# Eight-core hybrid encoder layer: temporaries of odd head pairs, order of weight slots and held-back loads in the first tile

## The edit

In the first tile the odd pairs of heads use other temporaries: `FT2` lies in the residual tile, and `HB2` in the bf16 view of the FFN temporaries `t32b`. In the first tile, the weights of the h and r stages take any free slot: those of `w_in` groups 0 to 5 of all eight (`W0`), the later ones of the six of WR and WB (`W1`), and they are issued in one order (`load_order`). `wo` loads of the first tile follow one another from `wb3` on. The second tile's first load into WH waits for `wb1` of the first tile, its first into another pool for `wo3`; these, like all `gates`, order the issue and are no waits for data. The residual loads are gated one by one on `wb0` to `wb3`, the first up load on `wo3` (before `wo1`), the embedding and its projection on `wug5` (before `wo2`). `w_b` is read as fp32 in one tile only (before: two), and then from the scratch. The bias of the gating unit is staged in `acc`, not in `t32b`.

```diff
--- before.py
+++ after.py
@@ -53,11 +53,24 @@
 
 
 class Pool:
-    def __init__(self, name, tens, excl):
+    def __init__(self, name, tens, excl, bufs=None):
         self.tens = tens
-        self.bufs = [Buf(f"{name}{i}", excl) for i in range(len(tens))]
-        self.free = [(0.0, i) for i in range(len(tens))]
+        self.bufs = bufs or [[Buf(f"{name}{i}", excl)] for i in range(len(tens))]
+        self.own = [(0.0, i) for i in range(len(tens))]
         self.excl = excl
+
+    def best(self):
+        return min(self.own) + (self,) if self.own else None
+
+
+class Union:
+    def __init__(self, parts):
+        self.parts = parts
+        self.excl = parts[0].excl
+
+    def best(self):
+        c = [(p.best(), n) for n, p in enumerate(self.parts) if p.own]
+        return min(c, key=lambda x: (x[0][0], x[1]))[0] if c else None
 
 
 class VT:
@@ -78,6 +91,10 @@
 
     @property
     def buf(self):
+        return self.pool.bufs[self.i][0]
+
+    @property
+    def allbufs(self):
         return self.pool.bufs[self.i]
 
 
@@ -145,8 +162,8 @@
 
     def _emit(self, op):
         eng = op.eng
-        reads = [b.buf if type(b) is VT else b for b in op.ins]
-        writes = [b.buf if type(b) is VT else b for b in op.outs]
+        reads = [c for b in op.ins for c in (b.allbufs if type(b) is VT else (b,))]
+        writes = [c for b in op.outs for c in (b.allbufs if type(b) is VT else (b,))]
         waits = sorted(self._waits(eng, reads, writes), key=lambda w: self.ends[id(w[0]), w[1]])
         inner = waits.pop() if waits and eng in ("act", "dve", "pool") and op.dsem is None else None
         for sem, val in waits:
...
                             break
-                        m = min(f)[0] + LAT
+                        m = f[0] + LAT
                         if m > rt:
                             rt = m
                     if not ok:
@@ -312,8 +329,9 @@
                 cost += 1.3
                 cur = op.tset
             for v in op.alloc:
-                f = min(v.pool.free)
-                v.pool.free.remove(f)
+                f = v.pool.best()
+                v.pool = f[2]
+                v.pool.own.remove(f[:2])
                 v.i = f[1]
             free[e] = st + cost
             if op.dsem is not None:
...
@@ -436,6 +454,9 @@
         ACCY, ACCS = Buf("accy"), Buf("accs")
         lnt = sb("lnt", [128, 2, TT], F32)
         LRS, LNM = Buf("lrs"), Buf("lnm")
+        tb16 = t32b[:].rearrange("p a t -> p (a t)").bitcast(BF16).rearrange("p (a t) -> p a t", t=TT)
+        FT2 = [[(resid[:, 4 * s_ + k_, :], R[4 * s_ + k_]) for k_ in range(4)] for s_ in range(2)]
+        HB2 = [[(tb16[:, 5 * s_ + k_, :], Buf(f"hc{s_}_{k_}")) for k_ in range(5)] for s_ in range(2)]
         gs = sb("gs", [128, 2, TT + 2], F32)
         GS = Rot([(gs[:, i, :], Buf(f"gs{i}")) for i in range(2)])
         cy = sb("cy", [128, FC, 2], F32)
@@ -474,6 +495,8 @@
         WH = Pool("wsh", wsl[:NSLOT_H], False)
         WR = Pool("wsr", wsl[NSLOT_H:NSLOT_H + NSLOT_R], False)
         WB = Pool("wsb", wsl[NSLOT_H + NSLOT_R:], False)
+        W0 = Union([WH, WR, WB])
+        W1 = Union([WR, WB])
         nsl = {id(w): i for i, w in enumerate(wsl)}
 
         def ps(name, shape, dt):
@@ -499,11 +522,19 @@
         gates = {}
 
         def wload(pool, key, src, cols, tile, after=()):
+            first = tile == 0 and pool is not WB
+            if first:
+                grp = 0 if key[:4] in ("win0", "win1", "win2", "win3", "win4", "win5") else 1
+                pool = W1 if grp else W0
             v = VT(pool)
-            chain = (prev_load[id(pool)],) if id(pool) in prev_load else ()
-            st = 0 if key[:4] in ("win2", "win3", "win4", "win5") or key[:2] == "wo" else (
-                1 if key[:4] in ("win6", "wug0", "wug1") or key[:2] in ("wa", "wb", "wu", "wp") and key[:3] != "wuv" else 2)
+            chain = (prev_load[id(pool)],) if id(pool) in prev_load and not first else ()
+            st = 0 if key[:4] in ("win2", "win3", "win4", "win5") or key[:2] in ("wo", "wb") else (
+                1 if key[:4] in ("win6", "wug0", "wug1") or key[:2] in ("wa", "wu", "wp") and key[:3] != "wuv" else 2)
             chain = chain + tuple(after)
+            if tile == 1 and id(pool) not in prev_load:
+                chain = chain + (gates["wb1" if pool is WH else "wo3", 0],)
+            if tile == 0 and key[:2] == "wo":
+                chain = chain + (gates["wb3" if key == "wo0" else "wo%d" % (int(key[2]) - 1), 0],)
             if tile <= st:
                 o = fw.dma("pool", lambda v=v: s_wl[nsl[id(v.ap)]], [], [v],
                            lambda e, v=v, src=src: e.dma_start(out=v.ap[:, 0:cols], in_=src), cols * 128 * 4, chain)
@@ -517,7 +548,8 @@
                 dr, db = scratch[key]
                 o = fw.dma("sp", lambda v=v: s_wr[nsl[id(v.ap)]], [db], [v],
                            lambda e, v=v, dr=dr: e.dma_start(out=v.ap[:, 0:cols], in_=dr.ap()), cols * 128 * 2, chain)
-            prev_load[id(pool)] = o
+            if not first:
+                prev_load[id(pool)] = o
             gates[key, tile] = o
             return v
 
@@ -583,17 +615,18 @@
         def h_stage(t, b0, pairs=range(4)):
             xbf, XB = xbfs[t % 2], XBs[t % 2]
             for p in pairs:
+                FS, HS = (FT2, HB2) if t == 0 and p % 2 else (FT, HB)
                 setk(b0 + H_KEY[p], H_SPAN / 19.0)
-                wf = wload(WB if t == 0 and p % 2 else WH, f"win3_{p}", w_in[12 + p], SLOT, t)
+                wf = wload(WH, f"win3_{p}", w_in[12 + p], SLOT, t)
                 pf = [proj(wf, s, xbf, XB) for s in range(2)]
-                wi = wload(WB if t == 0 and p % 2 else WH, f"win4_{p}", w_in[16 + p], SLOT, t)
+                wi = wload(WH, f"win4_{p}", w_in[16 + p], SLOT, t)
...
@@ -615,19 +648,19 @@
                     fw.pe([wi] + XB, [v], fi, 256, 16)
                     fw.act([v], [ITM[ip][tp]], lambda e, v=v, tp=tp, ip=ip: e.activation(
                         out=itm[:, ip, 2 * tp:2 * tp + 2, :], in_=v.ap[:].rearrange("p (a c) -> p a c", c=256), func=AF.Copy))
-                wq = wload(WB if t == 0 and p % 2 else WH, f"win2_{p}", w_in[8 + p], SLOT, t)
+                wq = wload(WH, f"win2_{p}", w_in[8 + p], SLOT, t)
                 for s in range(2):
-                    q2, Q2 = HB[s][0]
+                    q2, Q2 = HS[s][0]
                     v = proj(wq, s, xbf, XB)
-                    th, TH = FT[s][3]
+                    th, TH = FS[s][3]
...
@@ -744,8 +777,8 @@
 
         def sgu_setup():
             af = (gates["win5_0", 0],)
-            bsf = t32b[:].rearrange("p a t -> p (a t)")[:, 0:1024].rearrange("p (g t) -> p g t", t=128)
-            BSF = [TB_.items[0][1], TB_.items[1][1]]
+            bsf = acc[:].rearrange("p a t -> p (a t)").rearrange("p (g t) -> p g t", t=128)
+            BSF = [ACCY, ACCS]
             fw.dma("sp", s_bs, [], BSF, lambda e: e.dma_start(out=bsf, in_=bsb_d.rearrange("p (g t) -> p g t", t=128)), 1 << 19, af)
             fw.dma("pool", s_ws, [], [WST], lambda e: e.dma_start(out=wsT[:].rearrange("p g t -> p (g t)"), in_=wsT_d), 1 << 19, af)
 
@@ -768,6 +801,20 @@
                     g = cbk * 2 + j
                     vu = proj(wu, j, xbf, XB)
                     fw.act([vu], [YA[g]], lambda e, v=vu, g=g: e.activation(out=ya[:, g, :], in_=v.ap[:], func=AF.Gelu_apprx_tanh), tset="G")
+
+        def load_order():
+            seq = []
+            for p in range(4):
+                seq += [f"win{c}_{p}" for c in (3, 4, 2, 5)]
+                seq += [("win1_%d", "win1_%d", "win0_%d", "win0_%d")[p] % (2 * (p % 2) + i) for i in range(2)]
+            for dp in range(4):
+                seq += [f"win6_{dp}", f"wa{dp}", f"win7_{dp}", f"wb{dp}"]
+            chain_loads(seq)
+
+        def chain_loads(seq):
+            for a, b in zip(seq, seq[1:]):
+                gates[a, 0].gate.append(gates[b, 0])
+                gates[b, 0].indeg += 1
 
         def r_stage(t):
             xbf, XB = xbfs[t % 2], XBs[t % 2]
@@ -835,9 +882,11 @@
                             dj = dp * 2 + j
                             fw.dve([T1, TH], [VN[dj // 2]], lambda e, t1=t1, th=th, dj=dj: e.tensor_tensor(
                                 out=mT[:, dj, :], in0=t1, in1=th, op=ALU.add))
+            if t == 0:
+                load_order()
             for i in range(4):
                 fw.dma("sp", s_r[i], [], R[2 * i:2 * i + 2], lambda e, i=i, t=t: e.dma_start(
-                    out=resid[:, 2 * i:2 * i + 2, :].rearrange("p k t -> p (k t)"), in_=xT[t, :, i * 1024:(i + 1) * 1024]), 1 << 19, (gates["wb1", t],))
+                    out=resid[:, 2 * i:2 * i + 2, :].rearrange("p k t -> p (k t)"), in_=xT[t, :, i * 1024:(i + 1) * 1024]), 1 << 19, (gates[f"wb{i}", t],))
             for dp in range(4):
                 wo = wload(WR, f"wo{dp}", w_o[dp], SLOT, t)
                 for j in range(2):
@@ -862,18 +911,13 @@
 
         def b_stage(t):
```

(35 more changed lines are left out.)

## The program it belongs to

```python
h = x @ w_in            # [1024, 8192]: u | v | q | f | i | og | g_a | g_b, 1024 columns each
# A: spatial gating in 128-position blocks, 8 groups
y_a = gelu(u) * (W_s @ layer_norm(gelu(v)) + b_s)
# B: HGRN2, 8 heads with a 128x128 state, in chunks of 64 positions
f = lb + (1 - lb) * sigmoid(f_pre);  k = 1 - f
S = diag(f_t) S + k_t i_t^T;  o_t = S^T silu(q_t)
y_b = rms_norm(o) * g_norm * silu(og)
merged = sigmoid(g_a) * (y_a @ w_branch[0]) + sigmoid(g_b) * (y_b @ w_branch[1])
x = layer_norm(ALPHA * x + merged @ w_out)
ffn = (gelu(causal_dwconv3(x @ w_up_gate)) * (x @ w_up_val)) @ w_down    # width 2816
ple = sigmoid(x @ ple_w_gate) * (p @ ple_w_proj)
x = layer_norm(ALPHA * x + ffn + ple)
```

## The kernel as it stood

| | before |
|---|---|
| three executions, us | 3086.82, 3079.98, 2697.57 |
| profiled execution, its time, us | 2691.09 |
| profiled span of the slowest core (core 4), us | 2689.5 |
| spans of the cores, us | 2654.0 to 2689.5 |
| mean granted TensorE clock of the cores | 0.960 to 0.974 |
| TensorE busy | 2485.1 us, 92% |
| VectorE busy | 1735.1 us, 65% |
| ScalarE busy | 1592.3 us, 59% |
| GpSimd busy | 209.5 us, 8% |
| moved by DMA | 430.19 MB |

### Profiler output for the unedited kernel

How to read it: one execution, slowest core, us unless ns; L and a number is a source line. 1 busy time by engine, 2 the same in 40 slices (tenths; PEclk the granted TensorE clock), 3 DMA queues, 4 the chain that set the end, 5 groups by cost and what they waited for, 6 DMA issues and landing times.

```text
span 2689.5 us, 39129 instructions; the slowest of 8 cores (2654.0 to 2689.5 us)
## 1 busy us (share of the span) xinstructions
PE 2485.1 (92%) x13666; PEld 1256.0 (47%) x13666; DVE 1735.1 (65%) x3043; ACT 1592.3 (59%) x2362; POOL 209.5 (8%) x567
## 2 busy tenths in 40 slices
PE   6889899878989999989999999999999999998797
PEld 4444354534445444454454544454444544553343
DVE  3855675647756487564875758756776658754664
ACT  4855784527755368462785649755686648842452
POOL 2101121010210001000010001000010000100010
PEclk9988799989999999999999999999999999998898
DMA  9967678697987648865345453455445453434243
GB/s 180 197 137 147 131 143 145 152 208 191 198 180 176 192 153 208 183 196 177 130 140 153 150 203 126 142 154 179 157 141 161 150 189 125 141 116 172 101 156 118
DMA packets 119709, 430.19 MB, mean 160 GB/s; under 512 B 13280, under 2 KB 13408, under 8 KB 119520
## 3 DMA queue, kind: packets, MB, share of 16 engines
q1 hardware_dynamic: 90000, 324.13, 35.0%
q0 software_dynamic: 29520, 103.56, 24.4%
HBM read 471.94 MB, written 59.24 MB: 198 GB/s over the span
## 4 chain that ended last, share of the span: by engine, by line
PE 77%; DMA 12%; ACT 6%; DVE 3%; issue 1%; POOL 0%; SPq 0%; ACTq 0%; POOLq 0%; DVEq 0%
PE pg L574 67%; PE pg L784 3%; DMA sb_wsl<-w_in 3%; PE pg L612 3%; DMA sb_wsl<-scr_win 2%; ACT sb_xbf L852 1%; DMA sb_wsl<-w_up 1%; DMA scr_wb<-sb_wsl 1%; DMA sb_wsl<-scr_wb 1%; DMA sb_xbf<-xT 1%; DMA sb_wsl<-w_o 1%; PE pg L907 1%; PE pg L665 1%; DMA sb_wsl<-w_b 1%; DMA scr_wug<-sb_wsl 1%
## 5 line engine op out<-in xcount | busy, mean ns | idle before, releaser
L574 PE MATMUL pg<-sb_xbf,sb_wsl 128*128 128x512 bf16 x6400 | 1491.5, 389 | 115.5 <-DMA sb_wsl<-w_in 39.5
L574 PEld LDWEIGHTS pg<-sb_xbf,sb_wsl 128*128 128x128 bf16 x6400 | 628.1, 100 | 873.9 <-issue 232.0
L574 PE MATMUL pg<-sb_arena,sb_wsl 128*128 128x512 bf16 x1408 | 311.2, 379 | 0.0
L829 DVE SCALAR_TENSOR_TENSOR sb_t32a<-sb_t32a,pg 128x512 f32<-128x512 f32 x96 | 65.8, 686 | 235.8 <-PE pg L574 229.0
L574 PEld LDWEIGHTS pg<-sb_arena,sb_wsl 128*128 128x128 bf16 x1408 | 137.2, 98 | 162.1 <-issue 0.3
L823 ACT ACTIVATE sb_t32a<-pg 128x512 f32<-128x512 f32 x96 | 56.8, 597 | 241.5 <-PE pg L574 218.2
L897 DVE TENSOR_TENSOR sb_arena<-pg,sb_t32b 128x512 bf16<-128x512 f32 x176 | 121.2, 689 | 105.8 <-PE pg L574 103.5
L886 DVE SCALAR_TENSOR_TENSOR sb_t32b<-sb_gs,sb_cst,sb_t32b 128x512 f32<-128x512 f32 x176 | 131.6, 748 | 82.8 <-ACT sb_t32b L884 81.9
L880 ACT ACTIVATE sb_gs<-pg 128x512 f32<-128x512 f32 x176 | 104.2, 592 | 115.7 <-PE pg L574 112.6
L677 DVE SCALAR_TENSOR_TENSOR sb_sh<-sb_sh,sb_el,pg 128x128 f32<-128x128 f32 x384 | 131.3, 342 | 40.9 <-PE pg L665 36.8
L881 POOL COPY sb_cy<-sb_gs 128x2 f32<-128x2 f32 x176 | 51.8, 294 | 1307.2 <-ACT sb_gs L880 1307.0
(11 more groups left out here) (150 smaller groups left out, 3388.2 us busy)
## 6 DMA issues: line engine op xcount, KB each, us to landing
sb_wsl<-scr_win SPq DMA_DIRECT2D x196, 512.0 KB, 4.2
sb_wsl<-scr_wug SPq DMA_DIRECT2D x66, 512.0 KB, 3.6
sb_wsl<-w_in POOLq DMA_DIRECT2D x60, 512.0 KB, 10.9
sb_wsl<-w_up POOLq DMA_DIRECT2D x55, 512.0 KB, 7.2
sb_wsl<-scr_wuv SPq DMA_DIRECT2D x55, 512.0 KB, 3.9
sb_wsl<-scr_wdn SPq DMA_DIRECT2D x40, 512.0 KB, 3.6
scr_win<-sb_wsl SPq DMA_DIRECT2D x32, 512.0 KB, 9.8
sb_resid<-xT SPq DMA_DIRECT2D x32, 512.0 KB, 7.8
```

What stands on the lines that cost most here:

```text
L574: last = e.matmul(out, lhsT=slot[:, k * 256 + j * 128:k * 256 + (j + 1) * 128], rhs=rhs3[:, k0 + k, :], start=(k0 + k == 0), stop=(k0 + k ...
L829: fw.dve([TH, v], [TH], lambda e, v=v, th=th: e.scalar_tensor_tensor(out=th, in0=th, scalar=1.0, in1=v.ap[:], op0=ALU.add, op1=ALU.mult), ...
```

## Timing with the edit

Run time went down by 1.5%.

| | before | after |
|---|---|---|
| median time, us | 2686.8 | 2647.1 |
| ratio, 95% interval | | 0.9854, 0.9829 to 0.9878 |
| profiled spans of the eight cores, us | 2654.0 to 2689.5 | 2616.7 to 2649.6 |
| granted clock of the cores | 0.960 to 0.974 | 0.975 to 0.979 |

The change makes the kernel 1.5% faster, 39 us, where 10 us were forecast. All times, ratios and means from here on are of executions that no slow die disturbed (four of each here). The 2697.57 us that the forecast set out from was the slowest of the four before.

A forecast was written before the change was run, and what follows sets the result against it. The prediction took TensorE, busy for 92% of 2697.57 us, as the bound. Terms 7 (DMA hole) + 6 (temporaries) - 3 (held-back loads) = 10 us off gave 2687 us, range 2655 to 2708, within 2% at 0.91.

The forecast's parts named there:

- Only the first 350 us can be won; the later tiles are left alone.: First 350 us: only TensorE's 51 us idle there can be won; the other 150 us idle lie in unchanged tiles.
- The held-back loads cost 3 us around the first norm.: First layer norm: later second-tile and up-projection loads leave TensorE less to fill with, a loss of 3 us.
- a piece of 25.39 us in the chain that ended last: Around the first layer norm: the w_o piece of 25.39 us was taken as hidden under second-tile work.
- The clock: nothing in the sum.: 175 to 350 us: a denser beginning may move the low-clock stretch; nothing in the sum, 10 us either way in range.
- the idle time alone, 51 us: First 350 us: TensorE idle 51 us in all, 16.3 us of it the first weight block, which comes no sooner.
- The filled DMA hole gives 7 us: 150 to 175 us, DMA share 0.24: eight slots in one order of need fill the hole, gaining 7 us.
- the separate temporaries 6 us: Head pairs, first 350 us: odd pairs in temporaries of their own let neighbouring pairs overlap, gaining 6 us.
- The small waits of the head pairs: First 350 us: 17.1 us of TensorE waits on small steps of the head pairs, of which 6 us were counted won.

## Looking back

### Why the prediction was wrong

The prediction had the sign and put the time at 2687 us, 10 us less than the 2697.57 us that it set out from, with 2655 us as the lower bound. The measured ratio is 0.9854 (0.9829 to 0.9878), 39 us less: medians of 2647.1 us after and 2686.8 us before.

**Main cause of the outcome.** The change has two parts of about 0.8% each, and the prediction priced one of them as a cost. Holding the residual, up and embedding loads back, and nothing else, took the kernel to 0.9921 (0.9892 to 0.9950), with the mean of the eight cores 24 us less than before on the same chip. All the rest of the change without it (weight slots in one order, separate temporaries, `w_b` scratch) gave 0.9921 too (0.9887 to 0.9954), 18 us by the mean. The whole change without the `w_b` scratch gained 35 us by the mean, so the two parts overlap by some 7 of 42 us; the timed ratios are too coarse to show it (0.9921 times 0.9921 is 0.9843). Both let the weights of the first tile arrive before other data: the first layer norm's output began at 289.3 us before, at 264.9 us with the loads held back alone, at 240.6 us with the rest alone and at 239.6 us with both (means of eight cores). Behind the second tile only the held-back loads act: tiles 3 to 8 took 1821 to 1825 us in every profile without them (for the temporaries alone on the four cores with an even clock) and 1811 to 1814 us in every one with them.

**"Only the first 350 us can be won; the later tiles are left alone."** This is the first step that failed: the first tile's output came 18 us sooner, the second tile's 26 us and the eighth tile's 39 us. The gates of the residual, up and embedding loads stand in stage functions that run for every tile. They changed the list scheduler's order from the end of the second tile on, and with it TensorE's waits for ScalarE's work on the head pairs: 16.5 us a core in tiles 3 to 8 before, 3.1 us after. Net of new waits this was worth 11 to 13 us. The diff showed it, since `(gates["wb1", t],)` has the tile number in it, while the words of the change spoke of the first tile. With the residual loads alone held back, tiles 3 to 8 took 1812.5 us, in an order of their own and with 6.3 us of these waits; the timed ratio, 0.9984 (0.9945 to 1.0022), does not settle that they carry it. Why a gate on these loads makes a better order was not tested.

**"The held-back loads cost 3 us around the first norm."** Wrong in sign. The prediction took the load of a `w_o` weight, a piece of 25.39 us in the chain that ended last, for hidden under second-tile work. TensorE was busy for only 75% of 250 to 300 us on the mean of the cores, and the granted clock there was 0.73 to 0.93. The last `w_o` load took 23.0 us from issue to landing and landed at 271.4 us (means of eight cores). With the three kinds of loads held back and nothing else it took 8.5 us and landed at 247.4 us; with the residual loads alone held back it still took 22.5 us, so it was the up and embedding loads that slowed it. The norm came 24 us sooner, and in 275 to 300 us TensorE was busy for 99.9% of the time.

**"The clock: nothing in the sum."** This step failed as well. The prediction read a clock of 0.77 at 175 to 200 us and 0.82 or less up to 350 us from core 4. At 325 to 350 us it was 0.90 there, and core 4 was one of two cores that stood at 0.81 for some 150 us; on the other six the clock was 1.00 from 200 to 250 us and low after the gaps only. On these six, the change took away 8.8 us of idle time in the first 350 us and 6.5 us of what matmuls lose there at a low clock (14.7 to 8.2 us); with cores 4 and 5 in the mean it is 5.9 and 12.0 us. Over the whole span it was 27 us of idle time and 11 us at a low clock on the six. So the idle time alone, 51 us, was no upper bound: on core 0, a few us of idle time were followed by matmuls at half pace, and a gap closed gave both back. Core 0 before, start, length and work in us, after a wait of 3.72 us and some 15 us later:

```profile
265.88 3.60 PE L574 MATMUL pg<-sb_xbf,sb_wsl 128*128 128x512 bf16 x8
...
281.48 7.07 PE L574 MATMUL pg<-sb_xbf,sb_wsl 128*128 128x512 bf16 x32
```

Eight of these matmuls took 3.60 us, 0.45 us each, and 32 took 7.07 us, 0.22 us each. The Trainium skill, "TensorE: Matmul & The Clock Gate" (Part 1, "What's actually happening"), says that the array is throttled by default and that activity releases the throttle. The stretches of core 0 agree: before, at 250 to 275 us, TensorE is idle for 7.3 of 25 us and the clock is 0.73; with the loads held back alone, at 275 to 300 us, it has no gap and the clock is 1.00.

**"The filled DMA hole gives 7 us, the separate temporaries 6 us."** The size was too small, and for the temporaries the mechanism was wrong. The rest of the change without the held-back loads gave 0.9921, 21 us, where these two were to give 13 us. The hole was filled: the DMA share at 150 to 175 us went from 0.24 to 0.98, and on core 1 the waits for fp32 weights beyond the first block fell from 12.2 to 2.5 us. The small waits of the head pairs, from which the temporaries were to win 6 us, did not fall: 17.2 to 21.1 us before and 21.0 to 24.0 us after on the four cores that have all their records in both profiles. Yet the temporaries were needed: the whole change without them took 0.9908, some 15 us more than with them, with waits for the up weights of 5.7 to 7.1 us against 0.4 to 4.3 us on these cores. By themselves, on the kernel before, they gave nothing (0.999, one execution). The whole change without the slot order took 0.993 (one execution), so the slots are worth some 20 us beside the others. The bf16 scratch of `w_b`, which the prediction left out, was rightly left out: 1.0001 (0.9974 to 1.0028) by itself.

**What stays open.** Which of the up and the embedding loads matters in the first two tiles was not tried apart. Nor is it shown why the two parts do not fully add up there; that both end with TensorE limited by the same arriving weights is argued from the DMA share of 1.0 from 25 to 250 us in the kernel after, not tested. The slots without the temporaries and the held-back loads were not tried, so how slots and temporaries need each other is known from leaving out one at a time only.

### What to carry to other kernels

Read in a diff which edits sit inside the loop over tiles before bounding the gain by one stretch: a gate on a prefetch acts in every tile, and under a list scheduler it can change the order of everything behind it. Where the DMA engines are full, the loads that nobody needs yet are the first thing to move; here that alone gave 0.8%, as much as all the reordering of slots and temporaries. Bound a gain by idle time plus the matmul time at low clock after each gap, not by idle time alone, and read the clock on more than one core. Compare a profile with several executions of its own kernel before taking small differences from it: here the profile of the kernel before was some 10 us slower than 32 other executions.

### What the runs showed of the hardware

A clock of 0.81 with TensorE fully busy is neither of its two levels (1.2 and 2.4 GHz, a share of 0.5 and 1.00), and it can hold on two cores of a die and not on the other two. The kernel before at 200 to 225 us, core 4 and then core 6 (window, length, busy us and instructions of TensorE matmuls, its weight loads, VectorE, ScalarE and GpSimd, then clock, DMA share, GB/s):

```profile
200.00:225.00 25.00, 25.00 (x126) 12.59 (x125) 9.46 (x19) 18.55 (x26) 1.58 (x3) 0.81 0.68 143
```

```profile
200.00:225.00 25.00, 24.84 (x153) 13.59 (x154) 13.24 (x25) 18.53 (x26) 2.11 (x4) 1.00 0.80 158
```

Cores 4 and 5 stood at 0.81, cores 6 and 7 of the same die at 1.00. The Trainium skill, "TensorE: Matmul & The Clock Gate" (Part 1), tells of a peak-current limiter at 13/16, 0.81, that takes the whole die once three of its cores run dense matmuls; the figure agrees with the trace, the whole die does not. Cores 4 and 5 lost some 36 and 37 us to the clock in the first 350 us against 11 to 17 us on the others, but were idle for less (51 and 44 us against 55 to 63 us). Their first tile's output came at 492.7 and 484.1 us, that of the others at 474.8 to 487.4 us. That less was lost because the arriving weights set the pace is argued, not shown.

In the profile of the temporaries alone cores 4 and 5 stood at 0.81 for 241 us early on, and cores 6 and 7 for 238 and 216 us near the end. There, core 4 and then core 6:

```profile
2550.00:2575.00 25.00, 25.00 (x117) 11.20 (x116) 15.33 (x23) 14.10 (x23) 3.29 (x15) 1.00 0.48 158
```

```profile
2550.00:2575.00 25.00, 24.82 (x95) 10.37 (x96) 12.11 (x17) 11.16 (x18) 2.13 (x12) 0.81 0.39 125
```
